# A decoder trunk: LayerNorm folded behind the next projection, and the odd layer's work moved into the projection's groups

**Profiler page.** The page is one execution under the profiler, slowest core; times in us unless marked ns, Lnnn a source line. Parts: engine busy times, 40 slices in busy tenths (PEclk is TensorE's granted clock), DMA queues, the critical chain, the costliest instruction groups (busy, mean ns, idle before and its releaser), DMA issues.

```text
span 2639.1 us, 51324 instructions
## 1 busy us (share of the span) xinstructions
PE 2441.2 (93%) x20534; PEld 2279.2 (86%) x20534; DVE 1472.7 (56%) x1695; ACT 991.0 (38%) x1117; POOL 87.0 (3%) x169
## 2 busy tenths in 40 slices
PE   4999998888979999999999799679899999999996
PEld 3778871577979999999999799569799999999996
DVE  3677777556665454445455644666654544444556
ACT  2233330344354344343343444233543443443433
POOL 0000013230000000000000000000000000000000
PEclk8999995888989999999999899879899999999998
DMA  7788779787535555555544354324355455455451
GB/s 284 256 311 311 267 196 267 249 262 262 177 136 200 209 199 203 186 204 200 208 181 176 128 203 175 128 77 176 113 182 183 175 182 183 175 182 184 175 182 75
DMA packets 99715, 515.98 MB, mean 196 GB/s; under 512 B 12824, under 2 KB 21048, under 8 KB 52512
## 3 DMA queue, kind: packets, MB, share of 16 engines
q1 hardware_dynamic: 88992, 467.90, 50.2%
q0 software_dynamic: 10624, 46.72, 5.4%
HBM read 508.17 MB, written 18.95 MB: 200 GB/s over the span
## 4 chain that ended last, share of the span: by engine, by line
PE 83%; DVE 8%; DMA 3%; ACT 2%; issue 2%; SPq 0%; POOL 0%; POOLq 0%; ACTq 0%; DVEq 0%
PE psa L414 25%; PE psa L415 24%; PE psa L416 24%; DVE wlo L1320 2%; DMA page<-in_cmp 2%; PE psa L577 2%; PE psm L450 1%; ACT whi L946 1%; PE psm L770 1%; PE psa L749 1%; DMA kbuf<-in_selk 1%; DVE yacc L1815 1%; PE psm L602 1%; DVE page L1336 1%; PE psa L602 1%
## 5 line engine op out<-in xcount | busy, mean ns | idle before, releaser
L1320 DVE TENSOR_TENSOR wlo<-wraw,whi 128x2048 fp32r<-128x2048 f32 x356 | 816.2, 2293 | 934.6 <-ACT whi L946 934.4
L414 PE MATMUL psa<-xhi,whi 128*128 128x264 f32 x3632 | 1050.4, 289 | 57.8 <-DVE xlo L1811 23.3
L946 ACT ACTIVATE whi<-wraw 128x2048 fp32r<-128x2048 f32 x356 | 681.5, 1914 | 1116.3 <-PE psa L416 1114.9
L415 PE MATMUL psa<-xlo,whi 128*128 128x264 f32 x3632 | 1041.0, 287 | 0.0
L416 PE MATMUL psa<-xhi,wlo 128*128 128x264 f32 x3632 | 1036.3, 285 | 0.0
L414 PEld LDWEIGHTS psa<-xhi,whi 128*128 128x128 f32 x3632 | 692.4, 191 | 95.0 <-issue 84.4
L415 PEld LDWEIGHTS psa<-xlo,whi 128*128 128x128 f32 x3632 | 692.5, 191 | 0.1
L416 PEld LDWEIGHTS psa<-xhi,wlo 128*128 128x128 f32 x3632 | 690.9, 190 | 0.0
L414 PE MATMUL psa<-hhi,whi 128*128 128x264 f32 x2048 | 582.6, 284 | 0.0
L415 PE MATMUL psa<-hlo,whi 128*128 128x264 f32 x2048 | 582.1, 284 | 0.0
L416 PE MATMUL psa<-hhi,wlo 128*128 128x264 f32 x2048 | 580.1, 283 | 0.0
(11 more groups left out here) (351 smaller groups left out, 1214.2 us busy)
## 6 DMA issues: line engine op xcount, KB each, us to landing
wraw<-in_w SPq DMA_DIRECT2D x356, 1024.0 KB, 4.8
page<-in_cmp SPq DMA_DIRECT2D x128, 384.0 KB, 4.8
kbuf<-in_selk SPq DMA_DIRECT2D x64, 192.0 KB, 5.5
kbuf<-in_selk POOLq DMA_DIRECT2D x64, 192.0 KB, 5.6
vbuf<-in_selv SPq DMA_DIRECT2D x64, 192.0 KB, 3.9
vbuf<-in_selv POOLq DMA_DIRECT2D x64, 192.0 KB, 4.0
o_win<-in_win POOLq DMA_DIRECT2D x8, 1533.0 KB, 7.7
kbuf<-in_wink SPq DMA_DIRECT2D x8, 768.0 KB, 6.6
```

The lines of the kernel that those rows point to most:

```text
L414: mm(out, wh, hi[:, k, :], start=(k == 0), stop=False)
L415: mm(out, wh, lo[:, k, :], start=False, stop=False)
L946: A(whi[:, p % 2, :], wraw[:, p, :], ACT.Copy).then_inc(s.hi_ready, 1)
L1320: V.tensor_tensor(wlo[:, p % 2, :], wraw[:, p, :], whi[:, p % 2, :].bitcast(F32), ALU.subtract).then_inc(s.lo_ready, 1)
```

**Starting point.**

| what | value |
|---|---|
| time, median of 3 (lowest to highest) | 2646.7 us (2639.17 to 2647.37) |
| profiled execution: its own time / its span | 2640.75 us / 2639.1 us |
| TensorE matmul busy | 2441.2 us (93%) |
| VectorE busy | 1472.7 us (56%) |
| ScalarE busy | 991.0 us (38%) |
| chain that ended last, by engine | PE 83%, DVE 8%, DMA 3%, ACT 2%, issue 2% |

**Computes.**

```python
def layer_norm(x, g, b):
    mu = jnp.mean(xf, axis=-1, keepdims=True)
    var = jnp.mean(jnp.square(xf - mu), axis=-1, keepdims=True)
    y = (xf - mu) * lax.rsqrt(var + LN_EPS)
    return (y * g + b).astype(x.dtype)

# each layer:  x <- LN(ALPHA*x + mixer(x));  x <- LN(ALPHA*x + sqrelu_mlp(x))
# odd mixer: h = x @ w_in_odd, split in pool (512), u (1536), v (1536)
#   pool: running means over 2, 4, 8, 16 tokens minus the token, a 128x128 matrix per group, a scale
#   u, v = gelu(u), gelu(v);  v <- LN per group of 384;  v <- triangular token mixing in chunks of 128, + bias
#   out = concat(pool, u * v) @ w_out_odd
```

**Change tried.** The three LayerNorms between stages are folded: the next projection multiplies the shifted, not yet normalized sum times the gain, and two more columns (gain and bias) give what is needed to correct its outputs. The final LayerNorm stays. Outputs are evicted by VectorE in three instructions (`evict`) instead of one on ScalarE. The normalized value that the residual needs is made later, in quarters (`whole`), behind the first four groups. In O_IN the columns come as pool, v, u; pool sums, copies and statistics of v, transposes, pool matrices and mixing stand inside groups 1 to 6, and the product with u at O_OUT's start.

```diff
-        xhi = new("xhi", [128, KT, NT], F32R)
+        xhi = new("xhi", [128, KT, NT + 2], F32R)
...
-            def group(G, hi, lo, xbase=None, hooks=None):
+            def group(G, hi, lo, xbase=None, hooks=None, w=NT):
...
+                            mm(out, wh, hi[:, k, 0:w], start=(k == 0), stop=False)
+                            mm(out, wh, lo[:, k, 0:w], start=False, stop=False)
+                            last = mm(out, wl, hi[:, k, 0:w], start=False, stop=(k == KT - 1))
...
+            for n in range(3):
+                group(G_OIN + 2 + n, xhi, xlo, None, v_hook(n), WX)
+            group(G_OIN + 5, xhi, xlo, None, pool_hook, WX)
+            group(G_OIN + 6, xhi, xlo, None, mix_hook, WX)
...
# ScalarE
+            def whole(L, i, dst, done):
+                act.wait_ge(s.z_norm, 4 * L + i + 1)
+                for k in range(4 * i, 4 * i + 4):
+                    ins = A(dst[:, k, :], yacc[:, k, :], ACT.Identity, scale=alph[:, 32 * L + k:32 * L + k + 1],
+                            bias=alph[:, 32 * L + 16 + k:32 * L + 17 + k])
...
+            def hidden(G, g, m, hb, first=None):
...
+                split(G + 1, 0)
+                for n in range(5):
+                    if n == 3:
+                        split(G + 1, 1)
+                    if n < 4:
+                        act.wait_ge(s.ev_done, hb + (28 if hb > 64 else 0) + 4 * m + n)
+                        A(stage[:, n, :], stage[:, n, :], ACT.Relu, bias=gb[:, n, 1:2]).then_inc(s.relu_done, 1)
+                    if n >= 1:
+                        act.wait_ge(s.sq_done, hb - 1 + 4 * m + n)
+                        A(hhi[:, bass.ds(4 * g + n - 1, 1), :], stage[:, n - 1:n, :], ACT.Copy).then_inc(s.hh_done, 1)
+                if first is not None:
+                    whole(first[0], first[1], yacc, s.y_init)
...
# VectorE
+            def evict(G, n, count):
+                dve.wait_ge(s.bank_done, 4 * G + n + 1)
+                V.tensor_copy(gb[:, n, :], psa[:, n, NT:NT + 2]).then_inc(s.gb_done, 1)
+                dve.wait_ge(s.gb_done, count)
+                V.scalar_tensor_tensor(stage[:, n, :], mean[:], gb[:, n, 0:1], psa[:, n, 0:NT], ALU.mult, ALU.add).then_inc(s.bank_free, 1)
+                dve.wait_ge(s.bank_free, 4 * G + n + 1)
+                V.tensor_tensor(stage[:, n, :], stage[:, n, :], rstd[:], ALU.mult).then_inc(s.ev_done, 1)
+
+            def whole(L, i):
+                v = yacc[:, 4 * i:4 * i + 4, :]
+                step(V.tensor_tensor(v, v, along(mean, 4), ALU.add))
+                V.tensor_tensor(v, v, along(rstd, 4), ALU.mult).then_inc(s.z_norm, 1)
...
+            def hidden(G, g, m, hb, first=None):
...
+                split(G + 1, 0)
+                dve.wait_ge(s.hid_ready, hb + 4 * m)
+                for n in range(6):
+                    if n == 4:
+                        split(G + 1, 1)
+                    if n < 4:
+                        evict(G, n, hb + (28 if hb > 64 else 0) + 4 * m + n)
+                    if 1 <= n < 5:
+                        dve.wait_ge(s.relu_done, hb - 1 + 4 * m + n)
+                        V.tensor_tensor(stage[:, n - 1, :], stage[:, n - 1, :], stage[:, n - 1, :], ALU.mult).then_inc(s.sq_done, 1)
+                    if n >= 2:
+                        dve.wait_ge(s.hh_done, hb - 2 + 4 * m + n)
+                        V.tensor_tensor(hlo[:, bass.ds(4 * g + n - 2, 1), :], stage[:, n - 2:n - 1, :],
+                                        hhi[:, bass.ds(4 * g + n - 2, 1), :].bitcast(F32), ALU.subtract).then_inc(s.hid_ready, 1)
+                if first is not None:
+                    whole(*first)
...
# VectorE, behind the last group of O_IN
+            odd_evict(6, 3)
+            split(G_OOUT, 1)
+            gate(1)
+            cat_lows(1, mixb, 0)
+            gate(2)
+            cat_lows(2, mixb, 4)
+            gate(3)
+            cat_lows(3, mixb, 8)
```

More of the change, by code:

```diff
@@ new lines, in total_hook, with hook, mean_hook @@
+            def total_hook(L):
+                def hook(p, n):
+                    if p == 1 and n == 1:
+                        pe.wait_ge(s.z_part, L + 1)
+                        mm(psm[:, 0, 0:NT], ones, s1[:], start=True, stop=True)
+                        mm(psm[:, 1, 0:NT], ones, s2[:], start=True, stop=True).then_inc(s.z_tot, 1)
+                return hook
+            def mean_hook(p, n):
+                if p == 0 and n == 3:
+                    pe.wait_ge(s.z_sum, 4)
+                    mm(psm[:, 0, 0:NT], ones, s1[:], start=True, stop=True).then_inc(s.z_mean, 1)
@@ L856, in mlp @@
             def mlp(G0, L, xbase, hbase):
-                with pe.Fori(0, 3) as f:
+                group(G0, xhi, xlo, (s.x_ready, xbase), total_hook(L - 1), WX)
+                with pe.Fori(1, 4) as g:
+                    group(G0 + g, xhi, xlo, None, None, WX)
+                group(G0 + 4, hhi, hlo, (s.hid_ready, hbase))
+                with pe.Fori(5, 8) as g:
+                    group(G0 + g, hhi, hlo)
+                with pe.Fori(1, 3) as f:
                     with pe.Fori(0, 4) as g:
-                        group(G0 + f * 8 + g, xhi, xlo, (s.x_ready, xbase))
+                        group(G0 + f * 8 + g, xhi, xlo, None, None, WX)
@@ L863, in mlp @@
                 with pe.Fori(0, 4) as g:
[L864 removed]
+                    group(G0 + 24 + g, xhi, xlo, None, None, WX)
                 group(G0 + 28, hhi, hlo, (s.hid_ready, hbase + 48))
[L866 to L869, removed]
+                if L == 1:
+                    group(G0 + 29, hhi, hlo)
+                    group(G0 + 30, hhi, hlo, None, shift_hook(L))
+                    group(G0 + 31, hhi, hlo)
+                else:
+                    with pe.Fori(5, 7) as g:
+                        group(G0 + 24 + g, hhi, hlo)
+                    group(G0 + 31, hhi, hlo, None, mean_hook)
+                    norm()
             group(G_EOUT, xhi, xlo, (s.x_ready, 20, 32))
[L872 to L875, removed]
+            group(G_EOUT + 1, xhi, xlo)
+            group(G_EOUT + 2, xhi, xlo, None, shift_hook(0))
+            group(G_EOUT + 3, xhi, xlo)
             mlp(G_MLP0, 1, 32, 1)
[L879 to L881 removed]
+            group(G_OIN, xhi, xlo, (s.x_ready, 48), total_hook(1), WX)
+            group(G_OIN + 1, xhi, xlo, None, None, WX)
             def v_rows(n, half):
[L885 removed]
+                pe.wait_ge(s.od_done, 4 * (2 + n))
                 if n and not half:
@@ L899, in v_hook, with pool_hook, mixing @@
                 return lambda p, c: v_rows(n, p) if c == 3 and p < 2 else None
[L900 to L916, removed]
+            def pool_hook(p, c):
+                if p == 0 and c == 3:
+                    pe.wait_ge(s.pool_d, 4)
+                    pe.wait_ge(s.vcopied, 9)
+                    for g in range(4):
+                        last = mm(psm[:, g, 0:NT], pw[:, g, :], pd[:, g, :], start=True, stop=True)
+                    last.then_inc(s.pool_mm, 1)
+            def mixing(n):
                 if n >= 2:
@@ L922, in _, with mix_hook @@
                 last.then_inc(s.mix_mm, 1)
+            def mix_hook(p, c):
+                i = 4 * (p - 2) + c
+                if not 0 <= i < 6:
+                    return
+                if i == 0:
+                    pe.wait_ge(s.wst_done, 1)
+                    pe.wait_ge(s.vn_done, 1)
+                    pe.wait_ge(s.cat_src, 16)
+                    for n in range(12):
+                        last = nc.tensor.transpose(psm[:, 2, 8 * n:8 * n + 8], vsam[:, 128 * n:128 * n + 128], ident[0:NB, 0:NB])
+                    last.then_inc(s.sgs_tr, 1)
+                mixing(2 * i)
+                mixing(2 * i + 1)
+            for n in range(3):
+                group(G_OIN + 2 + n, xhi, xlo, None, v_hook(n), WX)
+            group(G_OIN + 5, xhi, xlo, None, pool_hook, WX)
+            group(G_OIN + 6, xhi, xlo, None, mix_hook, WX)
             group(G_OOUT, xhi, xlo, (s.x_ready, 64))
[L925 to L928, removed]
+            group(G_OOUT + 1, xhi, xlo)
+            group(G_OOUT + 2, xhi, xlo, None, shift_hook(2))
+            group(G_OOUT + 3, xhi, xlo)
             mlp(G_MLP1, 3, 80, 65)
@@ L1185, in first_groups @@
                 for i in range(4):
-                    residual(i)
+                    residual(i, x, scale)
                 split(G0 + 1, 0)
                 split(G0 + 1, 1)
[L1189 to L1197, removed]
+                later(G0 + 1)
+                split(G0 + 2, 0)
@@ new lines, in first_groups, with gain, fold, high @@
+                split(G0 + 2, 1)
+            first_groups(G_EOUT, 8, ALPHA)
+            def gain(L, k):
+                return Pm("ln", 32 * L + k, 32 * L + k + 1)
+            def fold(L):
+                G2 = (G_MLP0, G_OIN, G_MLP1)[L] - 2
+                G3, Gn = G2 + 1, G2 + 2
+                def high(k0):
+                    act.wait_ge(s.z_cent, 4 * L + 4)
+                    for k in range(k0, k0 + 4):
```

(266 more changed lines are left out.)

321 lines of the change are left out of this document (131 added, 190 removed).

**Predicted.** From E_OUT on TensorE was taken to set the pace, except at three norms and behind O_IN; the change pays on VectorE. -55 - 50 + 45 + 35 + 35 + 7 = +17 us, put at 2658 us for possible overlap, between 2615 and 2690.

**Outcome.** Run time stayed within half a per cent, up by 0.49%.

| | before | after |
|---|---|---|
| median of 12 runs (lowest to highest) | 2647.23 us (2639.17 to 2655.35) | 2660.45 us (2656.98 to 2666.48) |
| ratio to before, 95% interval | 1 | 1.0049 (1.0033 to 1.0065) |
| span of the profiled execution | 2639.1 us | 2655.4 us |
| TensorE / VectorE / ScalarE busy | 2441.2 / 1472.7 / 991.0 us | 2466.3 / 1619.7 / 1007.5 us |

A forecast was written before the change was run, and what follows sets the result against it.

The forecast's parts named there:

- Second piece late: Hidden MLP groups: VectorE readies the second piece's remainder after 12.9 us, TensorE asks after 11.6; 1.4 us wait in 32 groups, +45 us.
- Normalized quarters in the way: First four hidden groups of each MLP: whole norm stands before the next split, 4.4 us late, eight times, +35 us.
- Norms: Three norms between stages: TensorE loses some 20.5 us at one, about 64 us in all; 55 us saved after remaining statistics.
- Odd stage: O_IN to O_OUT's start: 50 of the 60 us pause behind O_IN can go; new waits cost together some 35 us.
- the four groups in which waits of 3 us were expected: O_IN: normalization work delays splits in four groups at 3 us, part of the some 35 us.
- The expected wait at O_OUT's start: O_OUT's start: gate, rounding and remainder alternate, costing 12 us, part of the some 35 us.
- Two columns: Matmuls of 39 groups: two more columns in 264 cost 7 us.
- The rival: Hidden groups: evictions shorter or earlier, second pieces never wait, time near 2612 us; faster by over 0.3% was given 0.33.

**Why the prediction was right.**

**The cause, as measured.** The kernel became 13 us slower because VectorE and ScalarE, working in program order, reached the next group's weight splits late in all 32 hidden MLP groups (16 of each MLP's 32 groups make its hidden layer, the other 16, the product groups, multiply it out). These groups took 101 us longer, against 87 us won at the norms and in the odd stage. Moving instructions and leaving none out (evictions first, normalized quarters one group later, third split before the roundings) took the kernel to 2579.8 us, 0.973 of the time before; the stretch from E_OUT to the end became 88 us shorter than in the changed kernel. That much was the price of the order. About 13 us of the 101 remain, 0.4 us in each hidden group. They are no wait: with all three moves the matmuls of a hidden group, which have the two columns more, start every 123.4 ns, those of a product group every 121.4 ns.

**Forecast and time.** 2658 us was forecast, between 2615 and 2690; 2660.45 was measured, and the ratio to before, 1.0049, is clear of noise.

- *Second piece late by 1.4 us in each hidden group, 45 us.* Right in size and place. The forecast had that remainder ready 12.9 us after the third piece and TensorE asking for it after 11.6, which is 1.3 us; the trace shows it ready after 12.8, and TensorE standing 1.04 us for it. A hidden group without a normalized quarter grew by 42.2/24 = 1.76 us, of which 0.4 stays when all waits are gone, so the wait and the start after it cost 1.36 us. What the forecast did not see is that this wait hides another: with the evictions put first, and nothing else changed, only 0.65 us of it came back, for the third piece's split then stood behind the last rounding.
- *Normalized quarters in the way, 4.4 us in eight groups, 35 us.* Right in mechanism, but a term is missing. Moved one group later, the quarters cost nothing, and eight groups fell by 5.6 us each, 45 us. TensorE's wait for the third piece was 3.8 us, less than the 4.4 reckoned (from 2.5 us on VectorE and 2.1 on ScalarE, which are 4.6). The other 1.8 us, some 14 us over eight groups, are work at the lower clock: behind this wait the granted clock was 0.50 for some 3.4 us. The forecast priced every wait at its length.
- *Norms, -55 us.* Too little: the three groups with a norm lost 67.5 us, 22.5 each. The forecast took 20.5 us for a norm, put three at 64 us (they make 61.5) and kept 55, for the statistics that stay. It counted from 1846.4 us, when the last bank is read, but TensorE had by then stood for most of 5.4 us:

```profile
1847.23 1.25 PE L849 MATMUL psm<-s,const 128*128 128x264 f32 x2 [5.44 <-DVE s L1790]
```

Such a group took 47.9 us before, 24.6 more than a product group, and takes 25.3 to 25.6 us now, so the statistics fit in nearly whole.

- *Odd stage, -50 and +35, net -15 us.* Net -19.1. Of the intervals between the first splits of groups, the one with the pause took 84.0 us before. After the change the four groups in which waits of 3 us were expected take 27.1 to 27.3 us, where a product group takes 23.3, and the two intervals at O_IN's end and O_OUT's start 37.2 and 39.3 us. The expected wait at O_OUT's start is there. VectorE's timeline after the change alternates gate (L2139) and remainder (L2144), with waits for ScalarE's rounding between, and splits the third piece's weights only after them:

```profile
1729.34 1.46 DVE L2139 TENSOR_TENSOR mixb<-mixb,ub 128x264 f32<-128x264 f32 x4
1732.06 1.26 DVE L2144 TENSOR_TENSOR xlo<-mixb,xhi 128x1056 fp32r<-128x1056 f32 x1 [1.27 <-ACT xhi L1387]
...
1739.88 1.26 DVE L2144 TENSOR_TENSOR xlo<-mixb,xhi 128x1056 fp32r<-128x1056 f32 x1 [1.27 <-ACT xhi L1387]
1743.11 4.50 DVE L1440 TENSOR_TENSOR wlo<-wraw,whi 128x2048 fp32r<-128x2048 f32 x2 [1.98 <-ACT whi L994]
```

- *Two columns, 7 us over 39 groups.* Too little: 0.4 us in each of 32 hidden groups is 13 us without O_IN's seven.

The mechanism held, but that the time came within 3 us is in part luck, for the errors were of opposite sign: 12 us at the norms and 4 in the odd stage forecast too little gain, 14 in the hidden groups with their columns too little loss. The rival, evictions short enough for the second pieces not to wait, with some 2612 us, did not come about: an eviction took 1.08 us where 1.05 had been reckoned, and the second pieces did wait. The Trainium skill, "PSUM — Partial Sum Buffer", section "Engine vs sequencer instructions", says that the queues of ScalarE and VectorE are strictly first in, first out; the trace agrees: ScalarE's overdue third split started 0.1 us before the four normalizing instructions ended (1899.82 against 1899.91), and not earlier. Its buffer had been free since the first piece's last matmul ended, at 1893.0. What was not tried: the same moves in O_IN and at O_OUT's start, where the 17.5 us of waits for weights lie that remain with all three moves.

**What to carry to other kernels.**

When work is moved from a bare stretch into a stream that keeps TensorE busy, reckon for every buffer the time from its release to its refill, along the order of the instructions, and set it against what TensorE consumes meanwhile; VectorE was busy 16.0 of 25.0 us in a hidden group without a quarter and still came too late. In the fastest order tried, the evictions, which hand back the PSUM banks, stood right behind the first piece's split, then came the second piece's split ahead of the squares and the third's ahead of the roundings and remainders, and what nobody awaits soon, the normalized quarter, came a group later. Which of evictions and splits should come first was not tried apart. After the first wait is gone, look at the next piece: here the splits of the second piece, put forward alone, gave back 0.65 us of 1.36 in a group, and only with the third piece's put forward too did the rest come back. And price a wait by the trace: 3.8 us of waiting cost 5.6 us, since TensorE's clock was lower behind it.

**What the runs showed of the hardware.**

A wait of TensorE can cost more than its length. In each of eight groups a wait of some 3.8 us was followed by some 3.4 us at a granted clock of 0.50, 1.2 GHz, in which matmuls started every 0.22 us instead of every 0.12 us; TensorE was busy 25.4 to 25.8 us in such a group and 23.9 to 24.0 us in others of as many matmuls. The waits of about 1.0 us in hidden groups without a quarter left the clock at 1.00, and with the normalized quarters moved one group later, when the longer wait was gone, it stayed at 1.00 in those eight groups too.

Two more columns cost more than in proportion. A product group of 192 matmuls of 264 columns took 23.30 us, 121.4 ns each; a hidden group without any wait, of 266 columns, took 23.70 us, 123.4 ns each: 1.0 ns for a column, where 264 columns average 0.46 ns. Why was not settled; `xhi` and `xlo` lie with another stride too.

The Trainium skill, "TensorE: Matmul & The Clock Gate", section "Back-to-back issue gap", gives for an isolated matmul at full clock a gap of the columns over 2.4, plus 2.5 ns. By that, two columns in 192 matmuls would be 0.16 us, an estimate; the measured 0.40 us, in a stream of matmuls, is two and a half times that, and the measurement decides.
